# One layer of a hybrid attention and delta-rule encoder on eight cores: the entry layer norm shared by VectorE and ScalarE, its scaling done by quarters of the features, and the first halves of two key tiles multiplied first

## The chip, the cores and the metric

The kernel runs as one program on the 8 cores of a Trainium2 chip, without communication between them. The time is device microseconds of the slowest core, and the figure of a kernel is the median over its runs. TensorE (PE), VectorE (DVE), ScalarE (ACT), GpSimd (POOL) and SyncE (SP) each run their own instruction list in order and meet at semaphores. SP issues the loads of the weights.

## The reference, cut to what matters

Each row of 2048 features is first normalised; everything else reads the result:

```python
def layer_norm(x, g, b):
    mu = mean(x); var = mean((x - mu) ** 2)
    return (x - mu) * rsqrt(var + 1e-5) * g + b

xp, xs = layer_norm(x_prompt, ...), layer_norm(x_sample, ...)   # 256 prompt rows, 8 streams x 16 rows
proj = h @ w_in            # keys, values, queries, gates of 8 attention and 8 delta-rule heads
mix  = concat(attention heads, gated delta-rule heads) @ w_out
x    = layer_norm(alpha * x + mix)
y    = layer_norm(alpha * x + (silu(x @ w_gate) * (x @ w_up)) @ w_down)
```

Every core computes the keys, values and delta-rule state of all 256 prompt rows and of its own stream's 16 rows (272 columns called KV); queries, output projection and the feed-forward part are computed for 48 rows of its own.

## The kernel before, in words

**Entry.** A core loads 308 rows of x as three row tiles: tile 0 and tile 1 (128 prompt rows each) and tile 2 (52 rows: 16 sample rows, 32 own rows, halo). `weights_sp` issues them in the order 2, 0, 1, then the layer norm's gains, then the weight pieces. In `entry_dve`, VectorE does for each row tile in turn: wait for its load, four `bn_stats` over 512 columns (L614), one `bn_aggr` (L616), nine dependent instructions of one column for 1/sqrt(var + eps) (`row_rsqrt` L604, `rsqrt` L347 to L354), and one scaling of the 2048 columns in place (L618). In `entry_pe`, TensorE waits for all three tiles and then turns them: for each of 16 feature tiles k it makes three fp32 transposes (L582) into one of six PSUM banks; from the seventh k on it waits until the bank was read. VectorE reads the odd k, ScalarE the even k, with gain and shift (L624, L638), into `xn`. For each quarter of four k, ScalarE then writes the high part of the keys' columns (L643, `xs_hi`), VectorE the rest (L628, `xs_lo`), and each splits one weight piece.

**Weight pieces.** The weights come as 512 KB pieces of 128 x 1024 fp32, numbered g, in the order of `PIECE_OF`. Each is split: ScalarE writes `w_hi` (`split_act`, L363), VectorE the remainder `w_lo` (`split_dve`, L370). At most SPLIT = 4 split pieces wait for TensorE (`w_used`). Raw pieces land in three slots at first; the load of piece g is issued by SP when piece g-3 has been split by VectorE (semaphore `w_split`, L476 issues). A key tile (`kv_piece`, L392) takes two pieces, the feature tiles 0 to 7 and 8 to 15, with 24 matmuls each (per k: high x high, high x low, low x high; 272 columns). Key tile n accumulates in bank n % 2. Pieces 0 and 1 are the two halves of key tile 0, pieces 2 and 3 those of key tile 1.

**Order of the work.** Each engine walks the same list of g. After piece g, `tick_at(g)` gives it a step t of a side job: t = 0 after piece 1, t = 1 after piece 3, t = 2 after piece 5. Step 0 on VectorE is the convolution and activation of key tile 0 (`conv_dve` L779 and L781, `silu_dve` L800 and L802, with ScalarE's tanh L791 between). Step 1 has the prefix sums of the gates on TensorE (`sums_pe`, L701), which wait for `gl_ready`. After piece G_GATES = 1 the gates follow: `gates_pe` (L592) multiplies 24 narrow columns, VectorE copies the result into rows (`gates_dve`, L654 and L655), TensorE turns them (L597), and VectorE and ScalarE compute logarithms until `gl_ready` (last copy L680). On VectorE the order within one g is: split of piece g+4, the step t, then the gates. On ScalarE: split of piece g+4, emptying of a finished tile's bank (L1497, L1498), the step t, the gates.

Of the kernel before, what the change touches and what calls it, by code (L numbers as in the profile page):

```python
# [24 lines left out]
ALU = mybir.AluOpType  # L25
ACT = mybir.ActivationFunctionType
# [4 lines left out]
D = 2048  # L31
KD = D // P
# [38 lines left out]
    [(True, n) for n in range(FVT, KV_TILES)] + [(False, b) for b in range(B_FQ, BLOCKS)]  # L71
PIECE_OF = [(tile, n, i) for tile, n in ORDER
            for i in range(KD // UNITS if tile else (KD if n < B_DOWN else KF) // KPP)]
PIECES = len(PIECE_OF)
TILE_ACC = [ORDER.index((True, n)) for n in range(KV_TILES)]
BLOCK_ACC = [ORDER.index((False, b)) for b in range(BLOCKS)]
# [37 lines left out]
ROWS = [P, P, OWN]  # L114
X_ORDER = (2, 0, 1)
ENTRY_BANKS = 6
G_GATES = 1


LAYOUT = {}  # L120
# [54 lines left out]
def encoder_layer(nc, d):  # L175
# [3 lines left out]
    def sem(name):  # L179
        if name not in sems:  # L180
            sems[name] = top.enter_context(nc.semaphore(name))
        return sems[name]
# [4 lines left out]
    with top:  # L187
# [25 lines left out]
        def carve(region, at, *shape):  # L213
            n = int(np.prod(shape))
            names = [f"a{i}" for i in range(len(shape))]
            pattern = f"p ({' '.join(names)}) -> p {' '.join(names)}"
            return region[:, at:at + n].rearrange(pattern, **dict(zip(names, shape)))
# [85 lines left out]
        x_rows = [carve(region_ext, 0, D), carve(region_ext, D, D), carve(region_a, 0, D)[0:OWN]]  # L303
        wgs = xst[:, :, 0:48]
        gate_rows = carve(region_z, 0, 3 * P)[0:48]
        row_stats, row_mean, row_rstd = carve(region_vn, 0, 3, 4, 6), carve(region_vn, 72, 3, 2), carve(region_vn, 78, 3, 3)
        hst = carve(of_xs, 0, KF, 2 * HALF)
        mst = carve(of_xs, KF * 2 * HALF, KD, 2 * HALF)

# [260 lines left out]
                pool.wait_ge(sem(f"v_stored{slot}"), 16 * len(range(slot, H, VT)))  # L570


        def entry_pe(pe):

            pe.wait_ge(sem("ident_in"), 16)
            for t in X_ORDER:
                pe.wait_ge(sem(f"row_scaled{t}"), 1)
            for k in range(KD):
                if k >= ENTRY_BANKS:
                    pe.wait_ge(sem("xn_ready_dve" if k % 2 else "xn_ready_act"), (k - ENTRY_BANKS) // 2 + 1)  # L580
                for t, n in enumerate(ROWS):
                    last = nc.tensor.transpose(bank[2 + k % ENTRY_BANKS][:, t * P:t * P + n], x_rows[t][:, k * P:(k + 1) * P],  # L582
                                               ident[0:n, 0:n])
                last.then_inc(sem("rows_turned"), 1)

        def gates_pe(pe):

# [9 lines left out]
                last = nc.tensor.transpose(bank[5][:, 48 * t:48 * t + 48], gate_rows[:, t * P:(t + 1) * P], ident[0:48, 0:48])  # L597
            last.then_inc(sem("gates_ps"), 1)

        def row_rsqrt(dve, t):  # L600

            n = ROWS[t]
            y, x, tmp = (row_rstd[0:n, t, j:j + 1] for j in range(3))
            dve_link(dve, nc.vector.tensor_scalar(x, row_mean[0:n, t, 1:2], 1e-5, None, ALU.add))  # L604
            rsqrt(dve, y, x, tmp)

        def entry_dve(dve):
            V = nc.vector
            V.memset(cv, 0.0)
            for t in X_ORDER:  # L610
                n = ROWS[t]
                dve.wait_ge(sem(f"x_in{t}"), 16)
                for j in range(4):
                    last = V.bn_stats(row_stats[0:n, t, j, :], x_rows[t][:, j * CW:(j + 1) * CW])  # L614
                dve_link(dve, last)
                dve_link(dve, V.bn_aggr(row_mean[0:n, t, :], row_stats[0:n, t].rearrange("p j s -> p (j s)")))  # L616
                row_rsqrt(dve, t)
                V.tensor_scalar(x_rows[t], x_rows[t], row_mean[0:n, t, 0:1], row_rstd[0:n, t, 0:1], ALU.subtract, ALU.mult)\  # L618
                    .then_inc(sem(f"row_scaled{t}"), 1)
            dve.wait_ge(sem("vecs_in"), 16)  # L620
            for q in range(4):
                for k in (4 * q + 1, 4 * q + 3):
                    dve.wait_ge(sem("rows_turned"), k + 1)
                    V.tensor_scalar(xn[:, k, :], bank[2 + k % ENTRY_BANKS][:, 0:NT], vecs[:, 0, k:k + 1], vecs[:, 1, k:k + 1],  # L624
                                    ALU.mult, ALU.add).then_inc(sem("xn_ready_dve"), 1)
                k = slice(4 * q, 4 * q + 4)
                dve.wait_ge(sem("x_high"), q + 1)
                V.tensor_tensor(xs_lo[:, k, :], xn[:, k, 0:KV], xs_hi[:, k, :], ALU.subtract).then_inc(sem("xs_ready"), 1)  # L628
                split_dve(dve, q)
            dve.wait_ge(sem("wgs_high"), 1)  # L630
            V.tensor_tensor(wgs[:, :, 24:48], wg, wgs[:, :, 0:24], ALU.subtract).then_inc(sem("wgs_ready"), 1)

        def entry_act(act):
            act.wait_ge(sem("vecs_in"), 16)
            for q in range(4):
                for k in (4 * q, 4 * q + 2):
                    act.wait_ge(sem("rows_turned"), k + 1)
                    nc.scalar.activation(xn[:, k, :], bank[2 + k % ENTRY_BANKS][:, 0:NT], ACT.Identity,  # L638
                                         scale=vecs[:, 0, k:k + 1], bias=vecs[:, 1, k:k + 1]).then_inc(sem("xn_ready_act"), 1)
                act.wait_ge(sem("xn_ready_act"), 2 * q + 2)  # L640
                act.wait_ge(sem("xn_ready_dve"), 2 * q + 2)
                k = slice(4 * q, 4 * q + 4)
                nc.scalar.activation(xs_hi[:, k, :], xn[:, k, 0:KV], ACT.Copy).then_inc(sem("x_high"), 1)  # L643
                split_act(act, q)
            act.wait_ge(sem("wg_in"), 16)
            nc.scalar.activation(wgs[:, :, 0:24], wg, ACT.Copy).then_inc(sem("wgs_high"), 1)

# [827 lines left out]

        def tick_at(g):

            return g // 2 if g < 2 * TICKS and g % 2 else None


# [53 lines left out]
        with nc.Block() as block:  # L1534
# [15 lines left out]
            def _(pe):  # L1550
# [34 lines left out]
                        pv_pe(pe, (at - 3) // 2)  # L1585
                for g in range(PIECES):
                    kv_piece(pe, g) if PIECE_OF[g][0] else own_piece(pe, g)
                    if tick_at(g) is not None:
                        tick(tick_at(g))
                    if g == G_GATES:  # L1590
                        gates_pe(pe)
                    attend(g - G_FOX)
                    if g in own_steps:
                        own_steps[g](pe)
                    if g in TURN_AT:
                        turn_pe(pe, TURN_AT[g])
                    b = SUM_AT.get(g, 0)
                    if B_OUT <= b < B_FFN:
                        row_sum_pe(pe, res, 0, b - B_OUT)
                    if b >= B_DOWN:  # L1600
                        row_sum_pe(pe, res2, 1, b - B_DOWN)
                    if g == LAST_PIECE[B_FFN - 1]:
                        row_square_pe(pe, 0)
# [118 lines left out]
def layout(a):  # L1722
# [11 lines left out]
    parts = [column_tiles(m) for m in (gk, gv, fk)] + [column_blocks(gq), column_tiles(fv)] + [column_blocks(m) for m in (fq, gz, a["w_out"][0])] \  # L1734
        + [gate_up, column_blocks(a["ffn_w_down"][0])]
    w = np.concatenate([m.reshape(-1, P, PW) for m in parts])
    wg = np.ascontiguousarray(np.concatenate([ff, ga, gb], 1).reshape(KD, P, 24).transpose(1, 0, 2))
    vecs = np.stack([a["ln_in_g"], a["ln_in_b"], a["ln_mix_g"][0], a["ln_mix_b"][0], a["ln_ffn_g"][0], a["ln_ffn_b"][0]])
    shared = {
# [54 lines left out]
```

## Time and profile before

| | us |
|---|---|
| median of 3 runs | 908.54 (906.46 to 909.36) |
| profiled execution, its own time | 906.5 |
| its span, slowest core (core 3) | 904.7 |
| spans of the eight cores | 899.3 to 904.7 |

| engine | busy us | share of the span |
|---|---|---|
| PE matmul | 761.6 | 84% |
| DVE | 687.0 | 76% |
| ACT | 514.1 | 57% |
| POOL | 37.1 | 4% |

The whole core reads 219.78 MB from HBM. Busy shares are means over a kernel with three different parts: an entry, a long part with the keys and the state, and a last part with the output projection and the feed-forward weights. SP issues the load of piece 0 at 3.57 us. The chain that ended last is 37% DMA, 35% PE, 21% DVE and 5% ACT.

### The profile page before, as it was taken

To read this page: it belongs to the slowest core of one execution; us is meant where nothing else is said; L and a number is where in the kernel's file an instruction comes from. 1 tells how busy PE (TensorE), PEld (TensorE's weight loads), DVE (VectorE), ACT (ScalarE), POOL (GpSimd) and SP (SyncE) were. 2 spreads that over 40 slices of the span, in tenths; PEclk is the share of its full clock that TensorE was granted. 3 is DMA by queue.
4 is the path that set the end of the run, shared out by engine and by line. 5 is a ranking of instruction groups with operands and counts; after the bars stand their busy time and mean duration, and the time that the engine had idled before them with its cause. 6 is when DMAs were issued, how large, how long until landed. Compare 5 with 4: busy or idle time off the path is not lost.

```text
span 904.7 us, 11290 instructions; the slowest of 8 cores (899.3 to 904.7 us)
## 1 busy us (share of the span) xinstructions
PE 761.6 (84%) x4226; PEld 600.5 (66%) x4226; DVE 687.0 (76%) x933; ACT 514.1 (57%) x694; POOL 37.1 (4%) x56
## 2 busy tenths in 40 slices
PE   0989999999999998988896998787878777777784
PEld 0689999999888997756674665455544554445452
DVE  7667788857994347465997998887888878777776
ACT  0646554532333444445784887676776766667673
POOL 1120100100000006000000000000000000000000
PEclk9999999999999998999996999999999999999999
DMA  9335644454663447796999999999999999999991
GB/s 247 107 117 143 181 143 138 143 159 133 176 189 100 139 126 241 249 313 213 285 344 327 341 322 342 324 338 328 339 329 335 330 332 333 332 325 339 319 344 53
DMA packets 61815, 224.27 MB, mean 248 GB/s; under 512 B 7229, under 2 KB 8029, under 8 KB 61197
## 3 DMA queue, kind: packets, MB, share of 16 engines
q1 hardware_dynamic: 60257, 218.52, 74.3%
q0 software_dynamic: 1504, 5.04, 2.0%
q8 instruction: 33, 0.54, 0.3%
q14 instruction: 21, 0.17, 0.1%
HBM read 219.78 MB, written 3.76 MB: 247 GB/s over the span
## 4 chain that ended last, share of the span: by engine, by line
DMA 37%; PE 35%; DVE 21%; ACT 5%; issue 2%; SPq 0%; ACTq 0%; DVEq 0%
PE bank L392 20%; DVE w_lo L370 12%; DMA raw<-in_w 9%; DMA region_ext<-in_w 6%; DMA region_x<-in_w 4%; DMA region_z<-in_w 4%; ACT w_hi L363 4%; PE bank L423 4%; DMA region_t<-in_w 4%; DMA S<-in_w 2%; DMA kc<-in_w 2%; DMA vcb<-in_w 2%; DMA region_vn<-in_w 2%; PE bank L950 1%; PE bank L966 1%
## 5 line engine op out<-in xcount | busy, mean ns | idle before, releaser
L370 DVE TENSOR_TENSOR w_lo<-raw,w_hi 128x1024 fp32r<-128x1024 f32 x146 | 177.3, 1225 | 99.7 <-ACT w_hi L363 98.9
L423 PE MATMUL bank<-w_hi,xst 128*128 128x512 f32 x448 | 198.7, 443 | 48.5 <-DVE w_lo L370 41.5
L363 ACT ACTIVATE w_hi<-raw 128x1024 fp32r<-128x1024 f32 x146 | 152.8, 1054 | 134.1 <-PE bank L392 67.2
L392 PE MATMUL bank<-xs,w_hi 128*128 128x272 f32 x1024 | 200.9, 295 | 1.4 <-DVE xs L628 0.7
L423 PE MATMUL bank<-w_lo,xst 128*128 128x512 f32 x448 | 180.0, 402 | 0.0
L423 PEld LDWEIGHTS bank<-w_hi,xst 128*128 128x128 f32 x448 | 86.5, 193 | 119.3 <-DVE w_lo L370 86.5
L392 PEld LDWEIGHTS bank<-xs,w_hi 128*128 128x128 f32 x1024 | 163.2, 191 | 2.4 <-DVE xs L628 0.9
L392 PE MATMUL bank<-xs,w_lo 128*128 128x272 f32 x512 | 149.2, 291 | 0.0
L423 PE MATMUL bank<-w_hi,xs 128*128 128x512 f32 x240 | 105.8, 441 | 27.5 <-DVE w_lo L370 23.6
L392 PEld LDWEIGHTS bank<-xs,w_lo 128*128 128x128 f32 x512 | 97.5, 190 | 0.0
L423 PE MATMUL bank<-w_lo,xs 128*128 128x512 f32 x240 | 97.0, 404 | 0.0
L423 PEld LDWEIGHTS bank<-w_lo,xst 128*128 128x128 f32 x448 | 86.9, 194 | 12.1
L423 PEld LDWEIGHTS bank<-w_hi,xs 128*128 128x128 f32 x240 | 46.7, 195 | 65.2 <-DVE w_lo L370 35.7
L370 DVE TENSOR_TENSOR w_lo<-region_ext,w_hi 128x1024 fp32r<-128x1024 f32 x60 | 72.4, 1223 | 16.4 <-ACT w_hi L363 15.8
L363 ACT ACTIVATE w_hi<-region_ext 128x1024 fp32r<-128x1024 f32 x60 | 62.8, 1056 | 27.0 <-DMA region_ext<-in_w 23.2
L423 PEld LDWEIGHTS bank<-w_lo,xs 128*128 128x128 f32 x240 | 46.9, 195 | 7.0
L370 DVE TENSOR_TENSOR w_lo<-region_vn,w_hi 128x1024 fp32r<-128x1024 f32 x34 | 41.4, 1224 | 10.2 <-ACT w_hi L363 9.7
L370 DVE TENSOR_TENSOR w_lo<-region_t,w_hi 128x1024 fp32r<-128x1024 f32 x35 | 42.4, 1222 | 6.4 <-ACT w_hi L363 5.6
L363 ACT ACTIVATE w_hi<-region_vn 128x1024 fp32r<-128x1024 f32 x34 | 35.8, 1057 | 17.2 <-DMA region_vn<-in_w 11.0
L363 ACT ACTIVATE w_hi<-region_t 128x1024 fp32r<-128x1024 f32 x35 | 36.8, 1057 | 11.6 <-DMA region_t<-in_w 9.5
L370 DVE TENSOR_TENSOR w_lo<-region_x,w_hi 128x1024 fp32r<-128x1024 f32 x30 | 36.5, 1224 | 6.8 <-ACT w_hi L363 6.3
L448 PEld LDWEIGHTS bank<-cn,region_a 128*128 128x128 f32 x272 | 34.9, 191 | 6.7 <-ACT region_a L442 4.4
(350 smaller groups left out, 974.5 us busy)
## 6 DMA issues: line engine op xcount, KB each, us to landing
raw<-in_w SPq DMA_DIRECT2D x146, 512.0 KB, 4.8
region_ext<-in_w SPq DMA_DIRECT2D x60, 512.0 KB, 19.1
region_t<-in_w SPq DMA_DIRECT2D x35, 512.0 KB, 18.9
region_vn<-in_w SPq DMA_DIRECT2D x34, 512.0 KB, 18.8
region_x<-in_w SPq DMA_DIRECT2D x30, 512.0 KB, 19.1
vcb<-in_w SPq DMA_DIRECT2D x18, 512.0 KB, 18.8
region_vm<-in_w SPq DMA_DIRECT2D x18, 512.0 KB, 18.6
region_z<-in_w SPq DMA_DIRECT2D x18, 512.0 KB, 18.9
```

The source lines that it names most:

```text
L363: nc.scalar.activation(w_hi[:, g % SPLIT, :], slots[SLOT[g]], ACT.Copy).then_inc(sem("w_high"), 1)
L370: nc.vector.tensor_tensor(w_lo[:, g % SPLIT, :], slots[SLOT[g]], w_hi[:, g % SPLIT, :], ALU.subtract)\
L392: last = nc.tensor.matmul(bank[tile % 2][:, 0:KV], w[:, g % SPLIT, c], x[:, k, :], start=(k == 0 and j == 0), stop=(k == KD - 1 and j == 2))
L423: last = nc.tensor.matmul(bank[b % 2][:, :], rows[:, k, :], w[:, g % SPLIT, c], start=(k == 0 and w is w_hi), stop=(g == LAST_PIECE[b] and ...
L448: last = nc.tensor.matmul(bank[b % 2][:, i * 96:(i + 1) * 96], ev(b)[:, i * P:(i + 1) * P], const("fold"), start=True, stop=True)
L950: last = nc.tensor.matmul(bank[2 + g][:, m * P:(m + 1) * P], a_tile(j), U[:, j, :], start=True, stop=True)
L966: last = nc.tensor.matmul(bank[2 + g][:, m * P:(m + 1) * P], T[:, j, :], Z[:, j, :], start=True, stop=True)
```

## The change

The row statistics of tile 1 move to ScalarE: a copy with accumulation gives the sum, a square with the negative mean as bias and accumulation gives the sum of squares. VectorE takes the statistics of tiles 2 and 0, and one rsqrt chain of three columns serves all three tiles. Scaling goes by quarters of 512 columns: VectorE scales tiles 2 and 0, ScalarE tile 1. TensorE turns feature tiles k = 0 to 11, multiplies piece 0, turns k = 12 to 15, and goes on. Pieces 1 and 2 change places, in `PIECE_OF` and in the weights' layout, so the order is: first half of key tile 0, first half of key tile 1, second half of key tile 0, second half of key tile 1. The gates come after piece 2, and the side steps are t = 0 after piece 2 and t = 1 after piece 3. Splits of pieces 0 and 1 stand ahead of the quarters on both engines.

```diff
+PIECE_OF[1], PIECE_OF[2] = PIECE_OF[2], PIECE_OF[1]
-G_GATES = 1
+G_GATES = 2

-        def entry_pe(pe):
-            pe.wait_ge(sem("ident_in"), 16)
-            for t in X_ORDER:
-                pe.wait_ge(sem(f"row_scaled{t}"), 1)
-            for k in range(KD):
+        def turn_rows_pe(pe, tiles_of_k):
+            for k in tiles_of_k:
+                if k % 4 == 0:
+                    pe.wait_ge(sem("rows_scaled_dve"), k // 4 + 1)
+                    pe.wait_ge(sem("rows_scaled_act"), k // 4 + 1)
                 if k >= ENTRY_BANKS:
...
+        def entry_pe(pe):
+            pe.wait_ge(sem("ident_in"), 16)
+            turn_rows_pe(pe, range(0, 12))

+        def scale_rows_dve(dve, q):
+            for t in (2, 0):
+                n, c = ROWS[t], slice(q * CW, (q + 1) * CW)
+                last = nc.vector.tensor_scalar(x_rows[t][:, c], x_rows[t][:, c], row_mean[0:n, t, 0:1], row_rstd[0:n, 0, t:t + 1],
+                                               ALU.subtract, ALU.mult)
+            last.then_inc(sem("rows_scaled_dve"), 1)
+        def scale_rows_act(act, q):
+            c = slice(q * CW, (q + 1) * CW)
+            nc.scalar.activation(x_rows[1][:, c], x_rows[1][:, c], ACT.Identity, scale=row_rstd[:, 0, 1:2], bias=row_rstd[:, 3, 1:2])\
+                .then_inc(sem("rows_scaled_act"), 1)

         def entry_dve(dve):
-            for t in X_ORDER:
+            dve_link(dve, V.memset(row_mean, 1.0))
+            for t in (2, 0):
                 n = ROWS[t]
                 dve.wait_ge(sem(f"x_in{t}"), 16)
...
-                row_rsqrt(dve, t)
-                V.tensor_scalar(x_rows[t], ...).then_inc(sem(f"row_scaled{t}"), 1)
+                last = V.bn_aggr(row_mean[0:n, t, :], row_stats[0:n, t].rearrange("p j s -> p (j s)"))
+            dve_link(dve, last)
+            dve.wait_ge(sem("row_sums"), 1)
+            dve_link(dve, V.tensor_scalar(row_mean[:, 1, :], row_part[:, 1:3], 1.0 / D, None, ALU.mult))
+            y, x, tmp, shift = (row_rstd[:, j, :] for j in range(4))
+            dve_link(dve, V.tensor_scalar(x, row_mean[:, :, 1], 1e-5, None, ALU.add))
+            rsqrt(dve, y, x, tmp)
+            V.scalar_tensor_tensor(out=shift, in0=row_mean[:, :, 0], scalar=-1.0, in1=y, op0=ALU.mult, op1=ALU.mult)\
+                .then_inc(sem("row_rstd"), 1)
+            scale_rows_dve(dve, 0)
+            scale_rows_dve(dve, 1)
             dve.wait_ge(sem("vecs_in"), 16)
+            split_dve(dve, 0)
+            split_dve(dve, 1)
             for q in range(4):
...
-                split_dve(dve, q)
+                if q < 2:
+                    scale_rows_dve(dve, q + 2)
+                else:
+                    split_dve(dve, q)

         def entry_act(act):
+            act.wait_ge(sem("x_in1"), 16)
+            total, square = row_part[:, 1:2], row_part[:, 2:3]
+            act_link(act, nc.scalar.activation(row_junk, x_rows[1], ACT.Copy, accum_out=total))
+            act_link(act, nc.scalar.activation(row_part[:, 0:1], total, ACT.Copy, scale=-1.0 / D))
+            nc.scalar.activation(row_junk, x_rows[1], ACT.Square, bias=row_part[:, 0:1], accum_out=square).then_inc(sem("row_sums"), 1)
+            split_act(act, 0)
+            split_act(act, 1)
+            act.wait_ge(sem("row_rstd"), 1)
+            scale_rows_act(act, 0)
+            scale_rows_act(act, 1)
...
-                split_act(act, q)
+                if q < 2:
+                    scale_rows_act(act, q + 2)
+                else:
+                    split_act(act, q)

         def tick_at(g):
+            if g < 4:
+                return g - 2 if g >= 2 else None
             return g // 2 if g < 2 * TICKS and g % 2 else None
...
                     kv_piece(pe, g) if PIECE_OF[g][0] else own_piece(pe, g)
+                    if g == 0:
+                        turn_rows_pe(pe, range(12, KD))
```

## Rows read from the trace of the kernel before

**Rows 1.** Stretches: busy us (instructions) of PE, PEld, DVE, ACT, POOL; clock, DMA share, GB/s.
```profile
49.00:60.00 11.00, 8.79 (x59) 8.42 (x57) 6.87 (x25) 4.87 (x8) 4.06 (x5) 0.84 0.30 96
60.00:70.00 10.00, 10.00 (x85) 10.00 (x84) 5.72 (x16) 4.44 (x15) 0.00 (x0) 1.00 0.35 107
500.00:600.00 100.00, 86.35 (x357) 57.00 (x356) 88.50 (x88) 77.46 (x84) 0.00 (x0) 1.00 1.00 333
```
**Rows 2.** Chain of waits that ended last: start us, us, engine, tile, line.
```profile
53.38 7.77 PE bank L392 x48
61.15 1.91 PE bank L701 x18
...
69.60 6.05 PE bank L392 x48
...
823.54 18.69 DMA region_vn<-in_w
```
**Rows 3.** Timeline, VectorE and TensorE up to the first transpose: start us, us.
```profile
5.95 2.46 DVE L614 BATCH_NORM_STATS2 region_vn<-region_a 52x6 f32<-52x512 f32 x4 [4.50 <-DMA region_a<-in_x]
...
11.66 2.46 DVE L614 BATCH_NORM_STATS2 region_vn<-region_ext 128x6 f32<-128x512 f32 x4
...
14.45 0.15 DVE L604 TENSOR_SCALAR region_vn<-region_vn 128x1 f32<-128x1 f32 x1
...
16.18 1.35 DVE L618 TENSOR_SCALAR region_ext<-region_ext,region_vn 128x2048 f32<-128x2048 f32 x1
...
23.47 0.66 PE L582 MATMUL bank<-cn,region_ext 128*128 128x128 f32 x2 [23.47 <-DVE region_ext L618]
```
**Rows 4.** Issue of x tiles 0 and 1; us to landing: these, piece 0, a lone piece.
```profile
1.73 0.82 SPq L466 DMA_DIRECT2D region_ext<-in_x  x2
...
DMA to landing us min/median/max: 9.0/11.2/13.4
raw<-in_w SPq DMA_DIRECT2D x1, 512.0 KB, 15.2
raw<-in_w SPq DMA_DIRECT2D x1, 512.0 KB, 3.2
```
**Rows 5.** ScalarE: table load in the timeline, then two groups by shape, mean ns.
```profile
24.49 1.28 ACT L638 ACT_TABLE_LOAD   x1 [24.49 <-PE bank L582]
L829 ACT ACTIVATION_READ_ACCUMULATOR dec<-bank 128x1 f32 x17 | 3.7, 219 | 0.0
L363 ACT ACTIVATE w_hi<-raw 128x1024 fp32r<-128x1024 f32 x146 | 152.8, 1054 | 134.1 <-PE bank L392 67.2 <-DMA raw<-in_w 42.4 <-PE bank L423 24.4
```
**Rows 6.** Timeline, VectorE's round of one quarter; brackets: idle before, and its releaser.
```profile
38.33 1.29 DVE L628 TENSOR_TENSOR xs<-region_x,xs 128x1088 fp32r<-128x1088 f32 x1 [1.24 <-ACT xs L643]
39.54 1.22 DVE L370 TENSOR_TENSOR w_lo<-raw,w_hi 128x1024 fp32r<-128x1024 f32 x1
40.68 1.10 DVE L624 TENSOR_SCALAR region_x<-bank,vecs 128x308 f32<-128x308 f32 x2
```
**Rows 7.** TensorE: entry and later transposes (ns min/median/max), start of pieces 0 and 1.
```profile
L582 PE MATMUL bank<-cn,region_ext x32: 421/434/478, 23.5 to 37.2; 128*128 128x128 f32 x32
L815 PE MATMUL bank<-cn,kc x16: 270/272/307, 62.9 to 107.0; 128*128 128x128 f32 x16
37.79 0.82 PE L392 MATMUL bank<-xs,w_hi 128*128 128x272 f32 x2
41.97 0.42 PE L392 MATMUL bank<-xs,w_hi 128*128 128x272 f32 x2
```
**Rows 8.** Timeline, the gates before.
```profile
46.60 4.17 PE L592 MATMUL bank<-xs,xst 128*48 128x272 f32 x32 [0.46 <-DVE xst L631]
48.74 0.35 DVE L779 TENSOR_SCALAR region_cv<-region_ext,cw 128x275 f32<-128x275 f32 x1
52.98 0.27 PEld L597 LDWEIGHTS bank<-cn,region_z 48*128 48x128 f32 x3 [2.49 <-DVE region_z L655]
57.85 0.17 DVE L680 COPY region_vn<-lc 128x8 f32<-128x8 f32 x1
```

More of the change, by code:

```diff
@@ L305, in encoder_layer @@
         gate_rows = carve(region_z, 0, 3 * P)[0:48]
-        row_stats, row_mean, row_rstd = carve(region_vn, 0, 3, 4, 6), carve(region_vn, 72, 3, 2), carve(region_vn, 78, 3, 3)
+        row_stats, row_mean, row_rstd = carve(region_vn, 0, 3, 4, 6), carve(region_vn, 72, 3, 2), carve(region_vn, 78, 4, 3)
+        row_part, row_junk = carve(region_vn, 90, 3), carve(region_t, 0, D)
         hst = carve(of_xs, 0, KF, 2 * HALF)
@@ L598, in gates_pe @@
             last.then_inc(sem("gates_ps"), 1)
[L600 to L605, printed above, removed]
+        def scale_rows_dve(dve, q):
[8 more added lines that the diff above has]
+                .then_inc(sem("rows_scaled_act"), 1)
         def entry_dve(dve):
@@ L615, in entry_dve @@
                 dve_link(dve, last)
-                dve_link(dve, V.bn_aggr(row_mean[0:n, t, :], row_stats[0:n, t].rearrange("p j s -> p (j s)")))
-                row_rsqrt(dve, t)
-                V.tensor_scalar(x_rows[t], x_rows[t], row_mean[0:n, t, 0:1], row_rstd[0:n, t, 0:1], ALU.subtract, ALU.mult)\
-                    .then_inc(sem(f"row_scaled{t}"), 1)
+                last = V.bn_aggr(row_mean[0:n, t, :], row_stats[0:n, t].rearrange("p j s -> p (j s)"))
[9 more added lines that the diff above has]
+            scale_rows_dve(dve, 1)
             dve.wait_ge(sem("vecs_in"), 16)
+            split_dve(dve, 0)
+            split_dve(dve, 1)
             for q in range(4):
@@ L1736, in layout @@
     w = np.concatenate([m.reshape(-1, P, PW) for m in parts])
+    w[[1, 2]] = w[[2, 1]]
     wg = np.ascontiguousarray(np.concatenate([ff, ga, gb], 1).reshape(KD, P, 24).transpose(1, 0, 2))
```

## The prediction

> **What bounds the kernel now.** I read the stretches first, then the chain of waits, then the timeline of the first 62 us. In the stretches TensorE is busy all 10 us of 60 to 70 us, while from 500 to 600 us the DMA share is 1.00 at 333 GB/s [rows 1]. The chain says the same: it runs over TensorE's matmuls from 53.38 us, and late over single loads of 18.69 us [rows 2]. The late part moves a fixed number of bytes, and its loads are issued as slots come free, which hangs on the earlier work. So what the entry saves or loses arrives at the end one for one, and it can be read at one point: the prefix sums on TensorE, which begin at 61.15 us in the chain [rows 2]. From there both kernels have pieces 0 to 3 and the gates behind them, the same splits ahead, and the same lists. My sum is the time at which the changed kernel reaches this point.
>
> **Up to the first transpose.** Before, VectorE does three tiles in a row from 5.95 us, and TensorE begins at 23.47 us [rows 3]. Statistics cost 2.79 us a tile (14.45 - 11.66), the chain 1.73 us for nine links (16.18 - 14.45), 0.19 each [rows 3]. After, VectorE is done with tiles 2 and 0 at 5.95 + 2 x 2.79 = 11.5 us and then waits for ScalarE. ScalarE can't start before tile 1 has landed: it is the second of two loads that need 9.0 and 13.4 us [rows 4], the second issued half-way through 1.73 + 0.82, at 2.1 us [rows 4], so it lands at 15.5 us. (Before, that was hidden: VectorE came to it at 11.66 + 2.79 + 1.73 + 1.3 = 17.4 us.) ScalarE then pays the table load, 1.28 us, which today begins only when the awaited work has arrived [rows 5]; two passes over 2048 columns, each twice the split's 1.054 us less one fixed start, 2.0 us (1.8 to 2.1); two reads of the accumulator at 0.22; and the small copy, 0.2 [rows 5]. 15.5 + 1.3 + 4.0 + 0.45 + 0.2 + links 0.1 = 21.5 us. VectorE adds 11 links at 0.19, 2.1 us: 23.6 us. Three columns instead of one cost nothing I can see, as a link is all overhead.
>
> The first quarter's scaling on VectorE is two instructions of 512 columns. No row has this shape; a quarter of the 1.35 us one [rows 3] is 0.34, the 308-column read from PSUM is 0.55 [rows 6]. I take 0.45 each, 0.9 a quarter (0.7 to 1.1). ScalarE's part is 0.65 and lies beside it; its two splits fill its wait from 21.5 to 23.6 us, piece 0 having landed 15.2 us after its issue at 3.57 us [rows 4], at 18.8. TensorE begins at 24.5 us: 1.0 us later than before, although VectorE lost a third of its work. The table load and the late landing take the place of it.
>
> The Trainium skill (ScalarE: Activation LUTs, "What ACT_TABLE_LOAD costs") puts a table switch at 2.66 us with a drain of 1.38 us behind the load. By it the start would be 1.4 us later still and the end 910.1 us; the trace shows only the 1.28 us.
>
> **The quarters.** VectorE's second scaling ends at 25.4 and its splits of pieces 0 and 1 (1.22 each [rows 6]) at 27.8 us. A round is two bank reads 1.1, ScalarE's high part 1.2 (the idle time before L628), the low part 1.3 [rows 6], and now 0.9 of scaling in place of 1.2 of splitting: 4.4 us in place of 4.68. So the low parts are ready at 31.3 and 35.8 us, quarters 2 and 3 scaled at 32.2 and 36.6, the third low part at 40.2, the split of the third piece at 41.4 us.
>
> TensorE makes a k in 0.9 us at the slow rate (434 ns a transpose, 16 k from 23.47 to 37.79 us) [rows 3, 7]. Eight k last until 31.7; k = 8 waits for its scaling until 32.2; k = 11 ends at 35.8. Piece 0 then has its quarters 0 and 1. Before, piece 0 took 41.97 - 37.79 = 4.2 us [rows 7], against 3.0 at the full clock (6.05 for two pieces [rows 2]). I keep 4.2: 40.0 us. Then k = 12 to 15. After matmuls a transpose is a 272 ns instruction [rows 7], and I take 0.45 a k, 1.8 us, ended at 41.8. VectorE reads k = 13 and 15 until 42.6, high part 43.7, low part 45.0, split of piece 3 at 46.2 us. TensorE, beside this, does piece 1 until 44.8 and piece 2 until 47.9 us.
>
> **The gates.** TensorE's narrow matmuls take 4.17 us [rows 8]: 47.9 to 52.1. What it then waits for is VectorE's copy, and here the moved step costs. On VectorE, convolution and gates now stand behind the split of piece 6. SP issues load 6 when piece 3 is split, 46.2; it lands 3.2 us later [rows 4], 49.4; ScalarE splits until 50.5, VectorE until 51.7 us. From the convolution's start to the turned gates is 52.98 - 48.74 = 4.2 us [rows 8]: 55.9. TensorE idles 3.8 us, where it idled 2.2 us before (46.60 + 4.17 to 52.98). Then follows only piece 3, since three pieces are done. Before, pieces 2 and 3 took 7.77 us [rows 2]: 3.0 at the full clock and 4.7 in the low one, the granted clock being 0.84 in this stretch [rows 1], a mixture of 2.4 and 1.2 GHz. 56.3 + 4.7 = 61.0 us. The gates' other half, until `gl_ready`, takes 58.0 - 52.98 = 5.0 us [rows 8] and ends at 60.9: what had 3 us of slack before is now level.
>
> **Sum.** 61.0 to 61.2 us, against 61.15. One piece more was done before the gates (3.0 us), and of that 1.3 goes because they begin later (47.9 for 46.6) and 1.6 in the longer idle stretch. POOL's copies, `small_in` and the constants are done or as far ahead as before. Net 0.0, with the unknown terms rather late than early: +0.2. The profiled execution of 906.5 would become 906.7; on the median of 908.54, which lies 2.0 above it, the forecast is 908.7 us. A measurement tells this kernel from no change by about 0.3%, 2.7 us.
>
> **Rivals.**
> Faster. The load doesn't gate the split of piece 6. If piece 3 is split 1.5 us earlier (first transposes from 23.0, because the table load runs before the tile has landed, and scaling at 0.35), the split of piece 6 hangs on TensorE's piece 2 alone, the wait after the gates shrinks to 2 us, and the clock stays up over it: -1.5 - 1.7 (7.77 against 6.05) = 905.5 us. For it: idle VectorE from 11.5 to 21.5. Against it: the table load at 24.49 came after its wait. It decides where load 6 lands before piece 2 ends. Chance 0.14.
>
> Slower. TensorE's clock falls where the transposes stand between matmuls. Twelve transposes at 0.31 spacing instead of 0.15 are +1.9 us on the way to piece 3's split, all of which reaches the gates; and an idle stretch of 4 us and more puts all of piece 3 at the low rate, 5.4 for 4.7, +0.7. With the +0.2 that is 911.5 us. For it: 14.3 us of unbroken entry transposes stayed at 434 ns, whereas 2 to 3 us of matmuls were enough to speed up piece 0 [rows 7]. Against it: only 1.8 us of them stand there, and 272 ns is seen between matmuls. It decides at k = 12 to 15: at 0.45 or 0.9 us a k. Chance 0.16.
> The Trainium skill (TensorE: Matmul & The Clock Gate, "PE-mode transpose") says that transposes don't raise the clock. By that rule the split sequence risks the low clock and the end would be 911.5; the entry's durations agree with it.
>
> Shared statistics work as meant but nothing follows. If ScalarE's branch ends at 20 us, everything up to the gates shifts by -1.3 and the end is 907.4, within the bound. Chance 0.2, beside 0.5 for the forecast itself; both count as no change.
>
> **How the numbers follow.** Faster by over 0.3%: 0.14. Within: 0.5 + 0.2 = 0.70. Slower: 0.16. The range goes from 905.8, near the faster case, to 911.6, which takes in the slower one.
>
> **What would show it.** Right: first transpose at 24 to 25 us; a table load at 15.5; k = 8 waiting briefly for VectorE's scaling; k = 12 to 15 at 0.45 us each; an idle stretch of TensorE of about 4 us after L592, ended by VectorE; L701 at 61 us. Wrong: a first transpose before 23, an idle stretch under 3, L701 beyond 63 or below 59 us, or an equal L701 with another end, which would mean that the late part doesn't follow the entry.

## The result, and the profile after

| | before | changed |
|---|---|---|
| median us | 909.33 (6 runs) | 912.69 (6 runs) |
| ratio | 1 | 1.0040 (1.0024 to 1.0057) |
| span of the profiled execution, slowest core | 904.7 | 911.6 |
| DVE busy us, ACT busy us | 687.0, 514.1 | 682.7, 521.7 |

The changed kernel is slower by 0.4%, 3.6 us; 908.7 was forecast, in a range up to 911.6, with a chance of 0.16 for slower. So the time lies outside the range and on a side that had little weight. Of the 4.0 us between forecast and median, 0.8 lie in the base, whose median was 908.54 over three runs and is 909.33 over six. In some executions one half of the chip shows a lower granted clock and the time is longer (951.41 us in one of the six here), and the ratios are taken without them.

The slowest core is now core 1. These stretches, with columns as in [rows 1], answer to that group:

```profile
49.00:60.00 11.00, 4.58 (x36) 4.12 (x34) 7.74 (x12) 1.94 (x5) 3.30 (x4) 0.85 0.62 188
60.00:70.00 10.00, 10.00 (x70) 10.00 (x71) 6.22 (x28) 4.77 (x9) 0.57 (x1) 0.82 0.17 51
500.00:600.00 100.00, 88.18 (x365) 59.98 (x363) 88.59 (x89) 78.94 (x85) 0.00 (x0) 0.98 1.00 333
```

From 49 to 60 us TensorE works 4.58 us, where it worked 8.79 [rows 1], and the granted clock is under 1.00 now from 60 to 70 us as well, a mixture of 2.4 and 1.2 GHz. The late part is as before: DMA share 1.00, 333 GB/s. So the place to look is the first 65 us. The chain of waits of the changed kernel (columns as in [rows 2]) goes through the place:

```profile
35.54 5.12 PE bank L394 x24
...
47.71 3.60 DMA raw<-in_w
51.33 1.07 ACT w_hi L365
52.42 0.37 DVE w_lo L372
...
53.57 0.99 DVE region_cv L820
54.58 2.13 DVE region_cv L822
56.73 0.52 DVE region_cv L822
57.28 0.52 DVE region_cv L822
...
59.92 4.89 PE bank L394 x24
64.81 1.91 PE bank L742 x18
```

L742 is the former L701, the prefix sums: 64.81 in place of 61.15 [rows 2]. These chains are of two different cores; the means over all cores, below, are 3.5 us apart. Ahead of it stands what the sum had: piece 0, the lone load, ScalarE's and VectorE's split, the convolution (L820, L822), piece 3. One entry differs in kind: the first of three equal multiplications of L822 holds the chain for 2.13 us, the two others for 0.52 each. The timeline shows what stands beside it:

```profile
48.82 4.13 PE L599 MATMUL bank<-xs,xst 128*48 128x272 f32 x32
...
53.01 0.46 POOL L517 MEMSET xst<- 128x192 f32 x2 [5.50 <-PE bank L599]
53.42 0.97 POOL L518 CAST xst<-region_x 128x832 fp32r<-128x832 f32 x1
53.57 0.97 DVE L820 TENSOR_SCALAR region_cv<-region_ext,cw 128x275 f32<-128x275 f32 x1
54.47 1.93 POOL L520 TENSOR_TENSOR xst<-region_x,xst 128x832 fp32r<-128x832 f32 x1
54.58 3.20 DVE L822 SCALAR_TENSOR_TENSOR region_cv<-region_ext,cw,region_cv 128x275 f32<-128x275 f32 x3
...
59.37 0.55 PE L604 MATMUL bank<-cn,region_z 48*128 48x48 f32 x3 [6.42 <-DVE region_z L696]
```

The reader is to see three things. L820 takes 0.97 us (0.35 in [rows 8]) and L822 3.20 us for three. GpSimd's copy L518 and subtraction L520 stand on the same microseconds, because they are released by the end of L599, the gates' matmuls. And L822's first instruction ends at 54.58 + 2.13 = 56.71 us, 0.3 us after L520 has ended at 56.40: that reads as held until GpSimd was done, not as run slowly, and e1 and e11 test it. TensorE then turns the gate rows at 59.37 us, after 6.42 us of idleness, where it had idled 2.2 us [rows 8].

The eight cores agree on the length (4.05 to 4.29 us); on some of them it is the second and third of the four instructions that are held (0.99 and 2.06 us), as their convolution starts a little earlier against the copies. Means over the cores are used from here. The columns, in us, are the start of the first transpose, of the gates' matmuls, the length of the first convolution, TensorE's idle time behind the gates' matmuls, the start of the prefix sums (both starts with their first weight load), and the last of the eight turns of the keys (L815 before, L856 after), a mark far enough behind to count what is given back later:

| kernel | transpose | gates | convolution | idle | sums | key turn | ratio to before (95%) |
|---|---|---|---|---|---|---|---|
| before | 23.9 | 47.0 | 1.97 | 2.21 | 60.7 | 106.8 | 1 |
| changed | 23.8 | 48.5 | 4.20 | 6.25 | 64.2 | 110.3 | 1.0040 (1.0024 to 1.0057) |
| e1, copies later | 23.9 | 48.1 | 1.98 | 3.88 | 62.0 | 108.7 | 1.0008 (0.9990 to 1.0026) |
| e2, gates ahead | 23.7 | 48.2 | 1.98 | 0.91 | 59.5 | 108.6 | 1.0021 (1.0006 to 1.0037) |
| e7, e2 and copies after the gates | 23.8 | 48.2 | 1.97 | 0.95 | 58.1 | 107.1 | 0.9999 (0.9985 to 1.0013) |
| e10, e7 and load order | 22.6 | 47.3 | 1.97 | 0.96 | 57.3 | 106.0 | 0.9978 (0.9965 to 0.9991) |
| e5, load order | 23.1 | 47.6 | 4.10 | 5.99 | 63.1 | 110.0 | none |
| e11, GpSimd only writes | 23.7 | 48.5 | 2.26 | 4.43 | 62.6 | 109.1 | not compared |
| e4, order alone | 24.1 | 48.0 | 4.17 | 6.32 | 64.0 | 110.6 | 1.0041 (1.0028 to 1.0053) |
| e3, statistics alone | 23.3 | 46.8 | 1.98 | 4.03 | 63.4 | 109.5 | 1.0029 (1.0013 to 1.0045) |
| e9, e3 and copies later | 23.4 | 46.8 | 1.98 | 1.93 | 60.3 | 106.6 | 0.9990 (0.9974 to 1.0007) |
| f2, e9 and gates ahead | 23.4 | 46.8 | 1.99 | 0.80 | 58.2 | 106.0 | 0.9970 (0.9957 to 0.9984) |
| f3, f2 and load order | 22.6 | 46.1 | 1.99 | 0.80 | 57.5 | 105.3 | 0.9965 (0.9949 to 0.9981) |
| e8, before, copies later | 23.7 | 46.8 | 1.98 | 1.56 | 59.6 | 106.0 | 0.9984 (0.9971 to 0.9998) |

Two things blur the marks. Of the eight cores before, all idle for the same 2.21 us; on five the granted clock then falls, 0.79 in the mean until the sums, and the way from the gate rows to the sums takes 8.0 us, while on three it stays at 1.00 and the way takes 6.5. And in the profiled executions of e1, e2, e4, e5 and e11 the granted clock stands at 0.81 on two to four cores of one half of the chip for some us between the second and the sixth key turn, with TensorE never idle. That adds 0.5 us to the mean key turn of e1 and e4, 0.7 to e5's, 0.4 to e11's and 0.2 to e2's, and none to the others.

With that the 3.5 us at the sums add up. The gates' matmuls end 1.5 us later and TensorE idles 4.05 us longer behind them; one piece less is left to do (3.0 us), and the low clock costs 1.0 us more than before.

### The profile page after: what moved, and what is told of

It is laid out like the page before. It is cut to its first block, busy times and chain, and to the rows that moved or that the text cites. A ratio compares the mean times of both kernels' runs of the same rounds, so it can differ in the third digit from the quotient of the medians.

```text
span 911.6 us, 11288 instructions; the slowest of 8 cores (900.9 to 911.6 us)
## 1 busy us (share of the span) xinstructions
PE 764.8 (84%) x4226; PEld 604.9 (66%) x4226; DVE 682.7 (75%) x918; ACT 521.7 (57%) x703; POOL 36.5 (4%) x56
## 4 chain that ended last, share of the span: by engine, by line
DMA 39%; PE 36%; DVE 18%; ACT 5%; issue 2%; SPq 0%; ACTq 0%; DVEq 0%
PE bank L394 20%; DVE w_lo L372 11%; DMA raw<-in_w 8%; DMA region_ext<-in_w 6%; DMA region_t<-in_w 6%; DMA region_x<-in_w 4%; DMA region_vn<-in_w 4%; ACT w_hi L365 4%; PE bank L425 4%; DMA kc<-in_w 2%; DMA S<-in_w 2%; DMA region_z<-in_w 2%; DMA vcb<-in_w 2%; DMA region_ext<-in_x 2%; PE bank L991 1%
## 5 line engine op out<-in xcount | busy, mean ns | idle before, releaser
L425 PE MATMUL bank<-w_lo,xst 128*128 128x512 f32 x448 | 182.3, 407 | 0.0
L425 PE MATMUL bank<-w_hi,xs 128*128 128x512 f32 x240 | 104.7, 436 | 26.6 <-DVE w_lo L372 23.4
L425 PEld LDWEIGHTS bank<-w_hi,xs 128*128 128x128 f32 x240 | 46.1, 192 | 65.0 <-DVE w_lo L372 34.3
```

Of the source, the lines that this page charges most:

```text
L425: last = nc.tensor.matmul(bank[b % 2][:, :], rows[:, k, :], w[:, g % SPLIT, c], start=(k == 0 and w is w_hi), stop=(g == LAST_PIECE[b] and ...
```

## Experiments

**e1: the copies after the gate rows.** The theory: GpSimd's copies hold the convolution.

```diff
             pool.wait_ge(sem("gates_ps"), 1)
+            pool.wait_ge(sem("gate_rows"), 1)
```

> The changed kernel, but GpSimd begins its two copies for the own rows (xst) only when VectorE has written the gate rows. Marks: the start of the prefix sums on TensorE, mean of the eight cores 60.8 us before and 64.4 us after the change, and the length of the first convolution on VectorE (four instructions, 2.0 us before, 4.2 us after on the slowest core). Theory (GpSimd's copies, which the moved step now meets, slow the convolution): the four instructions take 2.0 us again, prefix sums at 62.2 us, time 2.2 us below the changed kernel. Rival (the convolution is slow because of TensorE, ScalarE or a load at that time): it still takes 4.2 us, prefix sums at 64.4, time unchanged.

Measured as the theory says: the convolution is back at 1.98 us, the prefix sums come 2.2 us earlier, and in time 1.0040 becomes 1.0008 (the two intervals just touch). Its timeline:

```profile
52.27 0.36 DVE L821 TENSOR_SCALAR region_cv<-region_ext,cw 128x275 f32<-128x275 f32 x1
52.67 1.59 DVE L823 SCALAR_TENSOR_TENSOR region_cv<-region_ext,cw,region_cv 128x275 f32<-128x275 f32 x3
...
55.84 0.55 PE L605 MATMUL bank<-cn,region_z 48*128 48x48 f32 x3 [3.61 <-DVE region_z L697]
56.31 0.88 POOL L519 CAST xst<-region_x 128x832 fp32r<-128x832 f32 x1
```

The same four instructions, 0.36 and 1.59 us, with nothing moved but GpSimd's work. At the later mark 1.6 of the 2.2 us are left (110.3 to 108.7); the passing 0.81 of four cores, named above, is the rest.

**e11: GpSimd writes only.** Does any work of GpSimd do this, or its reading? Copy and subtraction are replaced by fills of the same elements; the own rows are zeros, so the output is wrong for them and the time is not compared.

```diff
-            nc.gpsimd.tensor_copy(xst[:, :, 0:OWN], xn[:, :, PROMPT:]).then_inc(sem("xst_high"), 1)
+            nc.gpsimd.memset(xst[:, :, 0:OWN].bitcast(F32), 0.0).then_inc(sem("xst_high"), 1)
...
-            nc.gpsimd.tensor_tensor(xst[:, :, HALF:HALF + OWN], xn[:, :, PROMPT:], xst[:, :, 0:OWN], ALU.subtract)\
-                .then_inc(sem("xst_ready"), 1)
+            nc.gpsimd.memset(xst[:, :, HALF:HALF + OWN].bitcast(F32), 0.0).then_inc(sem("xst_low"), 1)
+            pool.wait_ge(sem("xst_low"), 1)
+            nc.gpsimd.memset(xst[:, :, HALF:HALF + OWN].bitcast(F32), 0.0).then_inc(sem("xst_ready"), 1)
```

> The changed kernel in which GpSimd's copy and subtraction for the own rows are replaced by three fills of the same elements at the same place: the own rows' columns are zeros, so queries, output projection and feed-forward work on zeros, with the same instructions. Theory (VectorE's convolution is held up by GpSimd's reads of SBUF): the first convolution takes 2.0 us instead of 4.2, prefix sums at 62.0 us. Rival (any work of GpSimd does it, writes too): it takes 3.5 us or more. The whole time isn't to be compared, as zeros may change the clock.

Timeline, GpSimd and VectorE:

```profile
53.33 0.46 POOL L517 MEMSET xst<- 128x192 f32 x2 [5.50 <-PE bank L600]
53.70 0.97 DVE L821 TENSOR_SCALAR region_cv<-region_ext,cw 128x275 f32<-128x275 f32 x1
53.73 0.79 POOL L518 MEMSET xst<- 128x832 f32 x1
54.58 0.82 POOL L520 MEMSET xst<- 128x832 f32 x1
54.71 1.59 DVE L823 SCALAR_TENSOR_TENSOR region_cv<-region_ext,cw,region_cv 128x275 f32<-128x275 f32 x3
55.46 0.79 POOL L522 MEMSET xst<- 128x832 f32 x1
```

The theory holds for the three multiplications with two tensors from SBUF: beside two fills they take 1.59 us, as alone. It falls for the first instruction, the one with a single tensor: beside a fill it takes 0.97 us, as beside the copy. So there are two cases, and the theory as written had only one. The convolution is 2.26 us in the mean, of which the first instruction's delay makes 0.3. The Trainium skill (SBUF — State Buffer, "Who interferes with whom") states this split: a VectorE instruction with two SBUF inputs contends with a GpSimd instruction that reads SBUF, not with one that only writes; one in a two-port mode, which `tensor_scalar` can enter, contends with GpSimd's work in general; whichever comes first blocks the other for its whole length. The first half agrees with these rows. The second fits them: that the first instruction ran in a two-port mode is not shown directly, but each further column of the like scaling instruction costs 0.53 ns (0.53 us for 512, 1.35 us for 2048 [rows 3]) and one of the two-tensor split 1.2 ns (1.22 us for 1024, fixed part included [rows 6]).

**e4 and e3: each part alone.** In e4 statistics and scaling are those of before; pieces 1 and 2 exchanged, twelve turns ahead of piece 0 and four behind it, gates and step 0 after piece 2. In e3 it is the other way round:

```diff
-PIECE_OF[1], PIECE_OF[2] = PIECE_OF[2], PIECE_OF[1]
-G_GATES = 2
+G_GATES = 1
...
-            turn_rows_pe(pe, range(0, 12))
+            turn_rows_pe(pe, range(0, KD))
```

> The order part alone: statistics and scaling as in the kernel before, but pieces 1 and 2 exchanged, 12 feature tiles turned ahead of piece 0 and four behind it, gates and first side step after piece 2. Theory (the order part costs all): prefix sums at 63.5 to 64.5 us, time 3 to 3.5 us above the kernel before. Rival (it needs both parts together): prefix sums below 62 us, time within 1 us of the kernel before.

> The row statistics on both engines, the single chain and the scaling by quarters alone: pieces, gates and side steps in the old order, all 16 feature tiles turned ahead of piece 0. Theory (the statistics part gains and loses nothing, the order part costs all): prefix sums at 60.8 to 61.5 us, time within 1 us of the kernel before. Rival (the statistics part, with its late second landing and its quarters, is what costs): prefix sums at 63 us or later, time 2 us or more above the kernel before.

e4 came as forecast: sums at 64.0, 1.0041, the whole loss. The forecast for e3 missed: sums at 63.4 us for at most 61.5, and 1.0029. The parts don't add up, and each alone costs most or all of it. The timeline of e3 says why:

```profile
50.16 0.36 DVE L819 TENSOR_SCALAR region_cv<-region_ext,cw 128x275 f32<-128x275 f32 x1
50.55 1.59 DVE L821 SCALAR_TENSOR_TENSOR region_cv<-region_ext,cw,region_cv 128x275 f32<-128x275 f32 x3
52.18 0.43 ACT L831 ACTIVATE region_cv<-region_cv 128x275 f32<-128x275 f32 x1 [2.84 <-DVE region_cv L821]
52.55 0.88 POOL L517 CAST xst<-region_x 128x832 fp32r<-128x832 f32 x1
52.64 1.07 DVE L840 SCALAR_TENSOR_TENSOR kc<-region_cv 128x256 f32<-128x256 f32 x1 [0.50 <-ACT region_cv L831]
53.52 1.99 POOL L519 TENSOR_TENSOR xst<-region_x,xst 128x832 fp32r<-128x832 f32 x1
53.63 1.90 DVE L842 SCALAR_TENSOR_TENSOR ks<-region_cv 128x16 f32<-128x16 f32 x1
```

The convolution escapes, but the activation behind it is caught: 1.07 us for 256 columns, and 1.90 us for 16 columns, which is the length of L519. Before, the same two took 0.43 and 0.85 us: there too the last one met GpSimd. On every core the convolution starts 2.49 us behind the gates' matmuls, whose end releases the copies, where it started 2.14 us behind them before; 0.35 us made the meeting complete. Either part moves VectorE's work just far enough, and whichever instruction is caught, the gates wait out the copies.

**e9: e3 with the copies later.** The copies begin with `gl_ready`, when the gates are finished.

```diff
             pool.wait_ge(sem("gates_ps"), 1)
+            pool.wait_ge(sem("gl_ready"), 1)
```

> The statistics part alone, with GpSimd's two copies begun only when the gates are finished. Without that, the statistics part alone had its last key turn at 109.5 us (before: 106.8) and 5.1 us from the start of the convolution to the gate rows (before: 3.6). Theory (also there the cost is the convolution meeting GpSimd's copies): 3.6 us or less from convolution to gate rows, last key turn at 107.5 to 108 us, time within 1.5 us of the kernel before. Rival (the statistics part costs by itself): last key turn at 109 us or later.

Key turn at 106.6, better than the 107.5 to 108 of the theory; 0.9990 with 1 inside the interval. So this contention was the loss of the statistics part against the kernel before, which had a little of it too: against e8 below, the kernel before with the same line, e9 is still 0.6 us behind at the mark, of which 0.4 us is idle time behind the gates (1.93 for 1.56).

**e2 and e7: convolution and gates ahead of the split of piece 6.** This takes the load out of the gates' way. e7 also has e9's edit.

```diff
-                    split_dve(dve, g + SPLIT)
+                    if g != G_GATES:
+                        split_dve(dve, g + SPLIT)
...
                         gates_dve(dve)
+                        split_dve(dve, g + SPLIT)
```

(the same two edits on ScalarE)

> The changed kernel, but after piece 2 VectorE and ScalarE do the first convolution and the gates ahead of the split of piece 6. Theory (the split of piece 6 waits for its load and holds the gates back): the convolution starts about 49.5 us and ends before GpSimd's copies begin, TensorE waits under 1 us after the narrow matmuls instead of 5 to 6 us, its clock stays up through piece 3, prefix sums at about 59 us (the logarithms then end last), time 5 us below the changed kernel and 1 to 2 us below the kernel before. Rival (the wait is ended by the low parts and splits of pieces 3 to 5 on VectorE, not by the load): TensorE still waits 3 us or more, prefix sums at 62 us or later.

> The changed kernel with the first convolution and the gates ahead of the split of piece 6, and GpSimd's two copies begun only when the gates are finished. With the gates ahead alone the prefix sums began at 59.5 us, but the last key turn came at 108.6: TensorE waited for the logarithms, in which one 24-column instruction of VectorE took 1.65 us beside GpSimd's subtraction, and its clock fell. Theory (the same contention moved to the logarithms): that instruction takes under 0.3 us, prefix sums at 58.0 us, last key turn at 106 to 107 us, time 1.5 to 2.5 us below the kernel with the gates ahead alone. Rival (the late splits of pieces 6 and 7 gave the gain back): last key turn again at 108.5 us.

In e2 the idle time falls to 0.91 us and the sums begin at 59.5, as the theory says; the rival, that splits of pieces 3 to 5 end the wait, is out. But the time did not follow: 1.0021, and the key turn gained only 1.7 us. TensorE now waited ahead of the sums:

```profile
55.10 1.97 POOL L520 TENSOR_TENSOR xst<-region_x,xst 128x832 fp32r<-128x832 f32 x1
55.45 1.65 DVE L704 TENSOR_SCALAR dec<-dec 128x24 f32<-128x24 f32 x1
...
60.72 0.66 PE L742 MATMUL bank<-region_vn,cn 128*128 128x56 f32 x2 [2.53 <-DVE region_vn L721]
```

An instruction of 24 columns takes 1.65 us beside GpSimd's subtraction, 0.17 alone. e7 moves the copies behind it: sums at 58.1 (58.0 expected), 0.9999. Its key turn came at 107.1, a little later than the 106 to 107 expected. The contention has moved once more, onto the splits of pieces 6 and 7:

```profile
59.33 4.31 DVE L372 TENSOR_TENSOR w_lo<-raw,w_hi 128x1024 fp32r<-128x1024 f32 x2 [0.29 <-ACT w_hi L365]
59.75 2.81 POOL L521 TENSOR_TENSOR xst<-region_x,xst 128x832 fp32r<-128x832 f32 x1
```

Two splits in 4.31 us, for 2.35 elsewhere. From the first matmul of the sums to the last key turn e7 takes 49.0 us, the kernel before 46.0. On two cores TensorE idles 2.0 us for VectorE's second convolution, which stands behind these splits, and the granted clock is 0.78 until the next turn; on the other six it is 0.68 to 0.83 from the first key turn to the second. The rival, that the late splits give gains back, had named a real cost, though not one of its size.

**e5: the load order.**

```diff
-X_ORDER = (2, 0, 1)
+X_ORDER = (2, 1, 0)
```

> The changed kernel with row tile 1 (ScalarE's) loaded second and tile 0 (VectorE's) last. Marks, means of the eight cores: first transpose 23.8 us, prefix sums 64.2 us, last turn of the keys 110.3 us in the changed kernel (106.8 before). Theory (the late landing of ScalarE's tile sets the common chain, since ScalarE needs two passes of 2 us and VectorE 2.8 us): first transpose 1.3 to 1.7 us earlier, the same at both later marks, time 1.5 us below the changed kernel. Rival (something else holds the chain or the quarters, or the marks after it absorb the gain): last turn of the keys within 0.5 us of 110.3.

The first transpose came 0.8 us earlier (1.3 to 1.7 expected), the sums 1.1. The key turn came 0.35 us earlier as measured, which is the rival's case, but 0.7 us of passing low clock lie in it (see under the table), and without them it is the same 1.1: the theory was right in kind and too large. ScalarE's tile, landed second, is ready at 10.64 us in place of 16.46, but VectorE's, now last, comes at 17.30, and its 2.8 us end at 20.1, only 0.8 us ahead of the 20.94 of ScalarE's path. Only two runs can be compared, 911.9 and 912.9 us, so the time says nothing.

**e8, f2, f3, e10: in search of a better kernel.** e8 is the kernel before with e9's edit; f2 is e9 with the gates ahead, which in the old order means ahead of the split of piece 5; f3 adds e5's load order; e10 is e7 with the load order.

> The kernel before, but with GpSimd's two copies for the own rows begun only when the gates are finished. Theory (before, the convolution ended ahead of the copies, so the contention touched only three small instructions of VectorE, 0.4 to 0.7 us in all): the turned gates come 0.7 us earlier, last key turn at 106.0 to 106.8 us (106.8 before), time within 1 us of the kernel before. Rival (the copies cost the old order as much as the new): last key turn at 105 us, time 2 us below the kernel before.

> The statistics part alone in the old order of pieces, GpSimd's copies after the gates, and the first convolution and the gates ahead of the split of piece 5. Without the last edit TensorE waited 2.0 us for the gate rows and the last key turn came at 106.6 us. Theory (the split of piece 5 stands between): the wait falls to about 0.9 us, the clock holds over pieces 2 and 3, last key turn at 104.5 to 105.5 us, time 2 us below the kernel before. Rival (the late splits of pieces 5 and 6 hold up TensorE instead, as two splits then meet GpSimd's subtraction): last key turn at 106.5 us or later.

> The same, with row tile 1 loaded second and tile 0 last. Theory: first transpose 0.7 us earlier (22.7 us), and since TensorE's 16 unbroken turns follow on it, the last key turn 0.7 us earlier than without it. Rival (the quarters on VectorE set the pace, not the first transpose): no difference.

> The changed kernel with the gates ahead of the split of piece 6, GpSimd's copies after the gates, and row tile 1 loaded second. Without the load order: prefix sums 58.2 us, last key turn 107.1. Theory (early work arrives at the end one for one, unless TensorE then waits elsewhere): prefix sums at 57.4, last key turn at 106.4 us, time 0.5 us below the kernel before, which can't be told from no change. Rival (the key turns after the prefix sums wait for VectorE's second convolution, which the late splits of pieces 6 and 7 hold back): prefix sums at 57.4, last key turn unchanged at 107.1.

e8: key turn at 106.0 and 0.9984, 1.5 us for at most 1 expected; one line is worth 0.8 us at the mark in the kernel before, though 0.25 us of it stand already at the first transpose, which the line can't move. f2 and f3: TensorE idles 0.80 us instead of 2.21, and f3 is the fastest kernel of the study: 906.51 us, ratio 0.9965 (0.9949 to 0.9981). f2's key turn missed the forecast, 106.0 for 104.5 to 105.5: the sums gained 2.1 us on e9, the key turn 0.6. The trace of f2 has the 1.5 us:

```profile
58.50 5.46 DVE L371 TENSOR_TENSOR w_lo<-raw,w_hi 128x1024 fp32r<-128x1024 f32 x3 [0.29 <-ACT w_hi L364]
58.93 2.81 POOL L520 TENSOR_TENSOR xst<-region_x,xst 128x832 fp32r<-128x832 f32 x1
...
63.88 0.35 DVE L820 TENSOR_SCALAR region_cv<-region_ext,cw 128x275 f32<-128x275 f32 x1
...
69.07 0.44 PE L856 MATMUL bank<-cn,kc 128*128 128x128 f32 x2 [1.50 <-DVE ks L843]
```

Three splits (L371) stand ahead of the second convolution (L820) and meet GpSimd's subtraction, 5.46 us for about 3.5; the convolution comes late, and TensorE idles 1.5 us for its result ahead of the second key turn, on every core. So the wait that the edit took from the gates partly comes back one tile later. That is the rival's cause, late splits beside the subtraction, with a smaller cost than it gave. f3's load order is worth 0.7 us at each mark, as expected. e10 is ahead of e7 by 0.9 us at the sums and 1.1 at the key turn (106.0 for 106.4 expected), against its rival. The stretch of f3 that answers to 49 to 60 us:

```profile
49.00:60.00 11.00, 10.19 (x84) 9.81 (x82) 6.87 (x24) 6.90 (x11) 3.03 (x4) 1.00 0.11 44
```

TensorE is busy 10.19 of 11 us, and the granted clock is 1.00, the full 2.4 GHz. Behind the 0.8 us gaps of f2 and f3 it stays at 1.00 on all sixteen cores traced, behind the 2.2 us of before it fell on five of eight, behind the 6.3 us of the changed kernel on all.

Like must be compared with like here, since GpSimd's line helps the kernel before as well. At the key turn e8 (106.0) is level with f2 and e10, and ahead of e7 (107.1), which holds the whole change. In time, runs of the same session have a mean of 908.0 us for e8 and 906.3 for f3, so f3 is still 1.7 us ahead; f2's 0.7 us is not clear of the noise. What the shared statistics are worth in f3 is not isolated: the kernel before with the line, the gates ahead and the load order was not run.

## Why the prediction was wrong, step by step

**What bounds the kernel, and where to read it: right.** The sums came 3.5 us later in the mean, the last key turn 3.5 us, and the median went up by 3.4 and the ratio by 3.6 us. Where the sums differ from the end (e2: -1.2 us at the sums, +1.9 in the ratio), the later mark follows it (+1.8): e1, e3, e4 are at +1.9, +2.7, +3.8 us at the key turn and at +0.7, +2.6, +3.7 in the ratio. It is less exact for the last four kernels: e8, e10, f2 and f3 gained 0.8, 0.8, 0.8 and 1.5 us at the mark and 1.5, 2.0, 2.7 and 3.2 in the ratio, and where the rest was gained is open; the marks come from one execution each.

Steps compared on core 3, on whose rows the sum was made:

| step | predicted | measured |
|---|---|---|
| first transpose | 24.5 | 24.1 |
| piece 0 ends | 40.0 | 40.8 |
| k = 15 turned | 41.8 | 43.0 |
| gates' matmuls begin | 47.9 | 49.2 |
| convolution begins | 51.7 | 53.8 |
| gate rows turned from | 55.9 | 59.6 |
| sums begin | 61.0 | 65.2 |

**Up to the first transpose: nearly right, for partly wrong reasons.** The table load didn't follow the landing; it ran at 0.75 us, beside the loads. What puts it there wasn't tried. Against this the tile landed at 16.46 on this core, not 15.5. The passes took 1.91 and 2.00 us, the accumulator reads 0.19 (0.22), the two scaling instructions of a quarter 0.98 together (0.9). That TensorE doesn't start earlier, although VectorE gives up a third of its work, held.

**The quarters: 1.2 us too early.** Piece 0 took 5.4 us and not 4.2. I had carried over the time of before, where the pace rose after 2.2 us of matmuls; here it rose after 4.9 us (in the timeline, seven of eight feature tiles took 0.68 us, and 0.38 is the pace later; the profile's granted clock reads 1.00 over both stretches and doesn't show it). It is the range of that cost that I didn't take in. The four turns took 0.55 us each for 0.45.

**The load and the split of piece 6: right in kind.** The wait for a load issued at the split of piece 3 stands in the chain with 3.60 us, and e2 showed that it and the split held the gates: without them the idle time is 0.9 us. But the convolution behind it began 2.1 us late. The low part was 1.3 us late, the load took 0.3 us longer than the lone one of [rows 4], and 0.6 us came from a meeting that the sum didn't have either. On core 3 the split of piece 3 stands beside GpSimd's copy `xo`, and takes 1.85 us for 1.22:

```profile
45.01 1.95 POOL L513 COPY xo<-region_x 128x768 f32<-128x768 f32 x1 [1.47 <-ACT xs L681]
46.19 1.85 DVE L372 TENSOR_TENSOR w_lo<-raw,w_hi 128x1024 fp32r<-128x1024 f32 x1
```

The fourth split of the kernel before took the same 1.85 us, so this is no part of the difference between the kernels; that copy was left where it is in every run.

**From the convolution to the gates: the step that failed.** I wrote 4.2 us, "52.98 - 48.74", and took the duration along to its new place. It measured 5.8 on this core. In the old place the group had been nearly clear of GpSimd's copies, in the new one it stood under them for its whole length. The prediction says of them: "POOL's copies ... are done or as far ahead as before." They are released by the gates' matmuls, and the convolution was moved from ahead of that release to behind it. e1 took the meeting away, and 2.2 of the 3.5 us went with it at the sums, and 0.3 of the 0.4% in time; TensorE's idle time is then 3.88 us, for 3.8 in the sum. The 4.2 us were themselves not clean: they held a 16-column instruction of 0.85 us that takes 0.17 alone (e8).

**Piece 3: 0.4 us too short**, 5.1 for 4.7, at the low rate for six of its eight feature tiles. The sum on core 3 is 2.1 + 1.6 + 0.4 = 4.1 us, which is what the mark is off.

**The rivals.** Slower had 0.16 and the right direction, and its 911.5 us counts the +0.2 twice (908.54 + 0.2 + 1.9 + 0.7 is 911.3). But its place was wrong: the clock didn't fall at k = 12 to 15, where the transposes last 272 ns as in [rows 7]; there the case against it held. Its other half, piece 3 mostly at the low rate after a long idle stretch, happened. The faster rival's condition, load 6 ahead of piece 2, wasn't met. That none of the rivals spoke of GpSimd is the same miss as the failed step.

The 1.3 us by which e1 is still behind at the sums: the gates' matmuls end 1.3 us later, the idle time is 1.7 us longer, one piece less is left (3.0 us), and the low clock costs 1.4 us more than before. The sum had 1.3, 1.6 and 3.0 for the first three, and took piece 3 at 4.7 us with the same low clock as before. What stays open is why the table load ran early, and why the last kernels gained more in time than at the mark.

## What to carry to other kernels

A duration read from a trace belongs to its neighbourhood. Before a group of VectorE instructions is moved, look at what GpSimd does at the new place, and at what releases it: if the release is the event past which the group moves, they will meet. In the profile such a meeting has no wait to show it. It is a duration that doesn't fit its shape (16 columns in 1.90 us), and ends with the other engine's instruction.

When two edits each cost most or all of the loss alone, look for a third thing that both push into; here a wait added on an engine off the critical path gave back most of the loss. And when such a repair is found, give it to the kernel before too, or it will be counted as the change's own.

## What the runs showed of the hardware

GpSimd's copy and subtraction hold VectorE's instructions with two SBUF tensors until they end: 2.13 us in place of 0.52, 1.90 in place of 0.17. Fills of the same elements don't (1.59 us for three, as alone), yet a fill does hold an instruction with one tensor and a scalar (0.97 in place of 0.36), and the subtraction holds one of 24 columns for 1.65 us. Two additions whose other tensor lies in PSUM (L700 and L702 of e2, 72 columns) took 0.23 us each, in part beside the same copy and subtraction, as without them. GpSimd is held in turn: its subtraction took 2.81 us beside the splits and 1.93 to 2.01 beside smaller work.

ScalarE's first table load ran at 0.75 us, ahead of the wait for its data, where before it had come only after the wait (24.49 us, [rows 5]); an accumulator read after a pass of 2048 columns costs 0.19 us, no more than the 0.22 after 128 [rows 5].

Transposes between matmuls ran at 272 ns, those after idleness at 434 ns in the middle for 14 us before [rows 7]. The Trainium skill (TensorE: Matmul & The Clock Gate, "PE-mode transpose") says that transposes don't raise the clock; these rows agree by their pace (the profile's granted clock reads 1.00 there as well), and show besides that 2.2 us of them didn't lower it.
